# Modulation steps, zeroed row tables and row numbers moved in a two-layer decoder kernel

## The chip, the core and the metric

The kernel runs on one core of a Trainium2 chip. The metric is device microseconds (us) of one execution, lower is better. Before the change the median of three runs is 1539.92 us (1537.89 to 1541.11).

The core has five engines with queues of their own: TensorE (PE, matmuls), VectorE (DVE), ScalarE (ACT), GpSimd (POOL) and SyncE (SP, which here only issues DMA transfers). They run side by side and wait for each other through semaphores; each engine takes its own instructions in order.

## What is computed

A trunk of two decoder layers on 256 tokens of width 1024, in float32. Each layer is a mixer of three branches, merged by gates, and then a channel mixer: a dense SwiGLU in layer 0, a top-2-of-8 expert SwiGLU in layer 1. A conditioning vector c gives six modulation sections (adaLN) per layer. Cut to what matters here:

```python
c_act = silu(c)
for l in range(2):
    sh1, sc1, g1, sh2, sc2, g2 = split(c_act @ ada_w[l] + ada_b[l], 6)
    h = rmsnorm(x, norm_mix_w[l]) * (1 + sc1) + sh1
    a_b, a_c, a_h, b_q, b_f, b_i, b_g, c_u, c_v, gate_a, gate_b, gate_c = split(h @ w_in[l])
    y_a = short_conv_mixer(a_b, a_c, a_h) @ w_br_a[l]
    y_b = hgrn2_mixer(b_q, b_f, b_i, b_g) @ w_br_b[l]
    y_c = (c_u * causal_mix(rmsnorm(c_v))) @ w_br_c[l]
    merged = sigmoid(gate_a)*y_a + sigmoid(gate_b)*y_b + sigmoid(gate_c)*y_c
    x = x + g1 * (merged @ w_o[l])
    h = rmsnorm(x, norm_ffn_w[l]) * (1 + sc2) + sh2
    x = x + g2 * (swiglu(h) if l == 0 else top2_expert_swiglu(h))
return rmsnorm(x, final_norm_w)
```

Section 2 of a layer, which the change moves, is g1.

## The kernel before

**Weights as pieces.** All weights are read once, as pieces of 512 KB ([128 x 1024] float32). `dense_pieces` (L177) writes down their order, with the adaLN pieces strewn between those for matmuls. SP issues one load per piece (L497) into `raw`, a ring of 11 slots. The loop waits, before each load, until the piece 11 places earlier has left its slot, and it waits in order: a load that may not start holds all that stand behind it.

**Split pieces.** A piece for a matmul (`split` in the list) is cut into a high and a low part, so that three PE passes give float32 accuracy. ACT copies the high part (L1215, `split<-raw`), DVE subtracts it from the piece and keeps the low part (L1450 in the dense stages, in `low_parts`; L1947 for experts), and this frees the slot. The parts lie in `split`, a ring of 6. PE takes 24 matmuls for a dense piece (L667). ACT makes its high parts up to 5 pieces ahead (`AHEAD`), DVE its low parts at the places where the program calls `low_parts(n)` or `lows_beside(unit)` between its other work.

**adaLN pieces.** A modulation section is a product of a vector with a 1024 x 1024 matrix. DVE makes it: eight steps `product(s, k)` (L1513), one per piece, add into `adacc` (L1525 for k = 0, L1528 for the others), and each frees a slot of `raw`. PE sums over partitions later.

**The mixer on DVE** (`mixer`, L1719). In layer 1 it begins with the norm, `modulate`, and the steps k = 0 to 3 of section 2 (L1722 to L1724). In both layers, further down, come the mixing of v (four instructions, L1794), a wait for ACT's copy of u, u's product (L1802), two low parts, the steps k = 4 to 7 of section 2 (`ada_part(0, range(4, KD))`, L1812), the gated g (L1707), two reciprocals of the deviation of the heads (L1816, L1818; ACT's root stands before them, ACT L1233), two `o` products (L1823, L1824), four steps with the head norm (L1831), and then the branches. Branch c needs u's product only after branch a.

**Zeroed row tables.** The experts of layer 1 read their tokens from DRAM tables, `token_rows` (x) and `expert_rows` (y), whose rows must be zero ahead of that. `ZERO_BLOCKS` (L44) lists 16 blocks of 512 KB, 11 of x and 5 of y; `ZERO_AT` (L248) says behind which piece SP stores each (L512), from `sc`, a buffer of scores that POOL clears (L610) once layer 1's scores are no longer used (`s_zero`). Before, the 16 stores stand behind every second split piece of layer 1's branches. When all have landed (`s_fill`), POOL stores one last row of 4 KB (`s_yst`). POOL also clears `sc` at the start and after layer 0's scores are used (`s_sc`); DVE's `keep_scores` (L1689) waits for that before it writes the first scores of a layer (L1700).

**Row numbers.** In item 0 of the experts DVE works through 66 pieces with `item` (L2087). At the pieces of `ROUTE_AT` (L95) it also computes to which table row each token goes (`row_numbers` L2017, ten small instructions; `early_rows` L2045; `last_gates` L2061). POOL then scatters the token rows by four indirect stores.

Of the kernel before, what the change touches and what calls it, by code (L numbers as in the profile page):

```python
# [13 lines left out]
P = 128  # L14
# [12 lines left out]
KD = D // P  # L27
# [13 lines left out]
XROWS = CAP + -(-MAXI * CAP // P) * P  # L41
YFIRST = (NE - 1) * CAP
YROWS = YFIRST + -(-((MAXI - NE + 1) * CAP + 1) // P) * P
ZERO_BLOCKS = [("x", r) for r in range(CAP, XROWS, P)] + [("y", r) for r in range(YFIRST, YROWS, P)]  # L44


COLS = {n: 512 * c for c, n in enumerate(["ab", "ac", "ah", "q", "f", "i", "g", "u", "v"])}
# [44 lines left out]
G_END = [16, 16, 32, 32, 40, 44]  # L92
TURN_AT = {20: (0, 1), 36: (2, 3), HID: (4,)}
TURNED = [20, 20, 36, 36, HID]
ROUTE_AT = [8, 16, 24, 32]  # L95
GATHER_AT = HID + 8
FINAL = [[slice(0, D)], [slice(0, D // 2), slice(D // 2, D)]]
LAST_TURN = 2
# [146 lines left out]
WIDE = 64  # L245
MORE_AT = len(START) + 3
ADA_DONE = {s: START_ADA + KD * n for n, s in enumerate(s for s in ADA_ORDER if s != 1)}
ZERO_AT = {SPLIT_POS[NSPLIT - 4 * (3 * len(BRANCHES) + 2) + 8 + 2 * n]: b for n, b in enumerate(ZERO_BLOCKS)}  # L248
FFN_END = SIGNAL["ffn", NF - 1][2]
assert len(SPLIT_POS) == NSPLIT and len(ADA_POS) == NADA * KD - len(DIRECT)  # L250


def emptied(plan, upto, who):

    return sum(1 for _, w in plan[:upto + 1] if w == who)


def program(nc, x, c, ada_w, ada_b, norm_mix_w, norm_ffn_w, w_in, conv_w, lb_logits, hgrn_norm_w,
# [3 lines left out]
    with ExitStack() as ctx:  # L262
# [3 lines left out]
        def sem(name):  # L266
            return ctx.enter_context(nc.semaphore(name))
# [150 lines left out]
        s_fr = sem("final_reciprocal")  # L418
        s_items = sem("items_ready")
        s_prob = sem("top2_prob_ready")  # L420
        s_zero = sem("zero_rows_ready")
        s_fill = sem("dram_rows_zeroed")
        s_idx = sem("row_indices_ready")
        s_xst = sem("token_rows_scattered")
# [49 lines left out]
        def _(sp):  # L474
# [17 lines left out]
            for pos, (_, name, l, row, col, cols) in enumerate(PIECES):  # L492
                if pos >= RAW:
                    released(pos - RAW)
                k = PIECE // cols
                src = tensors[name][l, row:row + k * P, col:col + cols].rearrange("(k p) n -> p k n", p=P)
                sp.dma_start(raw[:, pos % RAW, :].rearrange("p (k n) -> p k n", k=k), src) \  # L497
                    .then_inc(s_raw[pos % RAW], 16)
                if pos in WHOLE_AT:
                    for n in WHOLE_AT[pos]:  # L500
                        if n == 0:
                            sp.wait_ge(s_rows, 1)
                        src = w_in[0, 0:512, COLS[START_GROUPS[n // 2]] + 256 * (n % 2):COLS[START_GROUPS[n // 2]] + 256 * (n % 2 + 1)]
                        sp.dma_start(whole(n).rearrange("p (k n) -> p k n", k=4), src.rearrange("(k p) n -> p k n", p=P)) \
                            .then_inc(s_whole[n], 16)
                if pos == MORE_AT:
                    for dst, more in more_small:
                        sp.dma_start(dst, more).then_inc(s_more, 16)
                if pos in ZERO_AT:
                    sp.wait_ge(s_zero, 1)  # L510
                    table, row = ZERO_AT[pos]
                    sp.dma_start({"x": xrows, "y": yrows}[table][row:row + P, :], scf[:, 0:D]).then_inc(s_fill, 16)  # L512

# [62 lines left out]
        def _(pool):  # L576
# [29 lines left out]
            pool.memset(sc[:, :, :, :], 0.0).then_inc(s_sc, 1)  # L606
            pool.wait_ge(s_ev, EVENT_AT["down1"] + 1)
            pool.memset(work[:, 4:6, :], 0.0).then_inc(s_cleared, 1)
            pool.wait_ge(s_ev, EVENT_AT[(1, "o")] + 1)
            pool.memset(sc[:, :, :, :], 0.0).then_inc(s_zero, 1)  # L610
            pool.wait_ge(s_zero, 1)
            pool.wait_ge(s_fill, 16 * len(ZERO_BLOCKS))
            pool.dma_start(yrows[YROWS - 1:YROWS, :], scf[0:1, 0:D]).then_inc(s_yst, 16)
            pool.memset(stored[:, :], 0.0).then_inc(s_ye, 1)
# [818 lines left out]
        def _(dve):  # L1433
# [7 lines left out]
            def settle():  # L1441
                dve.wait_ge(s_v, step[0])
# [19 lines left out]
            def lows_beside(key):  # L1462
                low_parts(SIGNAL[key][2] + (2 if key in START_UNITS else AHEAD - 1))
# [49 lines left out]
            def product(s, k):  # L1513

                n = ADA_DONE[s] - KD + k
                pos = ADA_POS[n]
                dve.wait_ge(s_raw[pos % RAW], 16 * (pos // RAW + 1))
                acc = scale_acc if s % 6 == 4 else adacc[:, :]
                if k == 0:
                    if s > 1 and s % 6 != 4:  # L1520
                        last = [t for t in ADA_ORDER if t != 1 and t % 6 != 4]
                        last = last[last.index(s) - 1]
                        dve.wait_ge(*((s_unit, SIGNAL["mod", last][1]) if last in DOWN_ADA else
                                      (s_ev, EVENT_AT[("ada", last) if last else ("half", 1)] + 1)))
                    TS(acc, raw[:, pos % RAW, :], cact[:, 0:1], None, ALU.mult).then_inc(s_afree, 1)  # L1525
                else:
                    dve.wait_ge(s_afree, n)
                    STT(acc, raw[:, pos % RAW, :], cact[:, k:k + 1], acc, ALU.mult, ALU.add).then_inc(s_afree, 1)  # L1528
# [160 lines left out]
            def keep_scores(l, j):  # L1689
                banks = event((l, "lev", j))  # L1690
                if j == 0:
                    dve.wait_ge(s_sc, l + 1)
                else:
                    dve.wait_ge(s_eD, emptied(EVENTS, EVENT_AT[(l, "lev", j - 1)], "D"))
                if j == NLEV - 1:
                    ins = dve.tensor_copy(sc[:, 2, :, :].rearrange("p h t -> p (h t)"), banks[0][:, :])
                else:
                    m = masks[:, j:j + 1, :].to_broadcast([P, HB, P])
                    for tt in range(TT):
                        ins = dve.copy_predicated(sc[:, tt, :, :], m, banks[tt][:, :].rearrange("p (h t) -> p h t", h=HB))  # L1700
                ins.then_inc(s_eD, 1)

            def gated(l, g, j, dst):

                bank = unit((l, g, j))
                dve.wait_ge(s_sig, SIG0[l] + {"q": 0, "g": 2}[g] + j + 1)
                TTN(half(dst, j), sig[:, j, :], bank[:, :], ALU.mult).then_inc(s_uD, 1)  # L1707
# [11 lines left out]
            def mixer(l):  # L1719
                if l:  # L1720
                    norm(l, 0)
                    modulate(DOWN_ADA[0])  # L1722
                    for k in range(4):
                        product(6 * l + 2, k)  # L1724
                else:
                    start_norm()
                    low_parts(4)
# [70 lines left out]
                        link(ins)  # L1798
                ins.then_inc(s_eD, 1)
                dve.wait_ge(s_eD, emptied(EVENTS, EVENT_AT[(l, "sgu")], "D"))  # L1800
                dve.wait_ge(s_uA, emptied(UNITS, UNIT_AT[(l, "u", 1)], "A"))
                TTN(UB, UB, YB, ALU.mult).then_inc(s_y, 1)  # L1802
                lows_beside((l, "u", 1))

                def ada_part(n, ks):

                    gates = SIGNAL[(l, "gate" + BRANCHES[n], 0)][2] - 2
                    for k in ks:
                        if n:
                            low_parts(gates + k + 1)  # L1810
                        product(6 * l + 2 + n, k)
                ada_part(0, range(4, KD))  # L1812

                gated(l, "g", 0, GS)
                dve.wait_ge(s_eA, emptied(EVENTS, EVENT_AT[(l, "ostat")], "A"))
# [1 line left out]
                low_parts(SIGNAL[l, "g", 0][2] + AHEAD)  # L1817
                link(dve.reciprocal(half(OSD, 1), half(OSD, 1)))  # L1818
                gated(l, "g", 1, GS)
                settle()  # L1820
                dve.wait_ge(s_y, 3 * l + 2)
                banks = event((l, "o"))
# [355 lines left out]
```

## Time and profile before

| what | value |
|---|---|
| median of 3 runs (lowest, highest) | 1539.92 us (1537.89, 1541.11) |
| profiled execution, its own time | 1537.35 us |
| its span, mean granted clock of PE | 1535.6 us, 0.996 |
| PE busy, and PE's weight loads | 1514.2 us (99%), 1366.9 us (89%) |
| DVE busy | 1297.6 us (85%) |
| ACT busy | 958.8 us (62%) |
| POOL busy | 31.8 us (2%) |
| DMA moved, mean rate | 471.01 MB, 307 GB/s |
| read from and written to memory | 454.69 MB, 15.21 MB |

The time of an execution is the device's own; the span goes from the first to the last record of the profile and is 1.75 us shorter. Busy time counts an engine's instructions where they overlap only once. All times in the rows below are us from the start of the span. In a timeline, `x4` is a run of four such instructions, and a bracket at its end tells how long the engine was idle before it, and what ended that.

### The profile page before, as it was taken

What the parts mean: (1) busy time and instruction counts of PE and PEld (TensorE: products, weight loads), DVE (VectorE), ACT (ScalarE), POOL (GpSimd) and SP (SyncE); (2) the same over time, 40 slices, a digit from 0 to 9 for tenths busy, and PEclk for the clock granted to TensorE, in tenths of its full rate; (3) what the DMA queues carried; (4) which work ended last, traced back from release to release, by engine and by line L of the source; (5) the groups of instructions that cost most, each with busy time, mean ns of one, the idle gap of its engine ahead of it and who ended that gap; (6) DMA issues with size and microseconds to landing.
All of it is one profiled execution on the core that took longest, in us unless ns stands there. A gap on an engine that the chain in (4) does not pass through costs nothing. (4 is left out here: it accounts for less than half of the span.)

```text
span 1535.6 us, 26186 instructions
## 1 busy us (share of the span) xinstructions
PE 1514.2 (99%) x9449; PEld 1366.9 (89%) x9449; DVE 1297.6 (85%) x1492; ACT 958.8 (62%) x1103; POOL 31.8 (2%) x46
## 2 busy tenths in 40 slices
PE   8999999999999999999999999999999999999997
PEld 7999999999999999999988888888888888888886
DVE  7996888787774797878699999999999999999998
ACT  3535444544534534544388788888878888788785
POOL 0000000000000000000010000000000000000100
PEclk9999999999999999999999999999999999999999
DMA  9943789388984643979479999999999999999993
GB/s 348 334 145 125 259 274 315 110 278 283 326 310 133 206 137 110 343 285 369 170 268 395 410 394 408 391 365 408 367 383 390 364 411 363 389 376 376 411 393 145
DMA packets 228897, 471.01 MB, mean 307 GB/s; under 512 B 16156, under 2 KB 130004, under 8 KB 228820
## 3 DMA queue, kind: packets, MB, share of 16 engines
q1 hardware_dynamic: 225056, 457.27, 82.0%
q0 software_dynamic: 3488, 12.59, 2.1%
q8 instruction: 51, 0.84, 0.2%
q14 instruction: 26, 0.21, 0.0%
q10 hardware_dynamic: 276, 0.09, 0.0%
HBM read 454.69 MB, written 15.21 MB: 306 GB/s over the span
## 5 line engine op out<-in xcount | busy, mean ns | idle before, releaser
L1215 ACT ACTIVATE split<-raw 128x1024 fp32r<-128x1024 f32 x750 | 783.8, 1061 | 368.4 <-PE psU L667 172.7
L1947 DVE TENSOR_TENSOR split<-raw,split 128x1024 fp32r<-128x1024 f32 x528 | 617.1, 1220 | 22.7 <-ACT split L1215 10.8
L667 PE MATMUL psU<-split,yS 128*128 128x512 f32 x2112 | 484.9, 390 | 0.2 <-DVE split L1947 0.2
L667 PE MATMUL psU<-hS,split 128*128 128x256 f32 x3840 | 471.9, 284 | 7.4 <-DVE split L1450 4.8
L667 PEld LDWEIGHTS psU<-hS,split 128*128 128x128 f32 x3840 | 465.0, 192 | 10.4 <-issue 7.0
L667 PEld LDWEIGHTS psU<-split,yS 128*128 128x128 f32 x2112 | 395.0, 188 | 82.0 <-DVE split L1947 0.8
L1450 DVE TENSOR_TENSOR split<-raw,split 128x1024 fp32r<-128x1024 f32 x222 | 264.3, 1219 | 63.6 <-ACT split L1215 63.2
L667 PE MATMUL psA<-split,hidE 128*128 128x512 f32 x1056 | 246.0, 392 | 0.0
L667 PEld LDWEIGHTS psA<-split,hidE 128*128 128x128 f32 x1056 | 196.4, 188 | 40.2
L1528 DVE SCALAR_TENSOR_TENSOR adacc<-raw,cact,adacc 128x1024 f32<-128x1024 f32 x56 | 71.8, 1282 | 3.9 <-DVE adacc L1528 0.5
L667 PE MATMUL psU<-yS,split 128*128 128x256 f32 x576 | 70.1, 283 | 0.0
L667 PEld LDWEIGHTS psU<-yS,split 128*128 128x128 f32 x576 | 69.6, 192 | 0.0
L667 PE MATMUL psA<-hid_hi,split 128*128 128x256 f32 x352 | 63.9, 284 | 0.3 <-DVE mod L1536 0.3
L667 PEld LDWEIGHTS psA<-hid_hi,split 128*128 128x128 f32 x352 | 55.0, 192 | 0.5 <-DVE mod L1536 0.5
L667 PE MATMUL psU<-split,hS 128*128 128x512 f32 x192 | 45.1, 392 | 0.0
L2103 DVE TENSOR_TENSOR hidE<-psA,hidE 128x512 fp32r<-128x512 f32 (+1 forms) x48 | 29.5, 642 | 14.9 <-ACT hidE L1215 14.9
L667 PEld LDWEIGHTS psU<-split,hS 128*128 128x128 f32 x192 | 35.6, 188 | 7.2
L667 PE MATMUL psA<-hid,split 128*128 128x256 f32 x128 | 36.2, 283 | 0.0
L1215 ACT ACTIVATE hidE<-psA 128x512 fp32r<-128x512 f32 (+1 forms) x48 | 25.2, 559 | 17.2 <-PE psA L1116 17.2
L1324 ACT ACTIVATE sig<-psU 128x512 f32<-128x512 f32 x24 | 14.1, 589 | 34.2 <-PE psU L667 25.0
L2096 DVE TENSOR_TENSOR sig<-sig,psU 128x512 f32<-128x512 f32 (+1 forms) x48 | 29.3, 638 | 6.6 <-PE psU L667 6.6
L667 PE MATMUL psA<-work 128*128 128x128 f32 x272 | 33.3, 275 | 0.0
(256 smaller groups left out, 845.8 us busy)
## 6 DMA issues: line engine op xcount, KB each, us to landing
raw<-in_moe_w_dram SPq DMA_DIRECT2D x496, 512.0 KB, 5.9
raw<-in_w_in_dram SPq DMA_DIRECT2D x116, 512.0 KB, 5.5
raw<-in_ada_w_dram SPq DMA_DIRECT2D x96, 512.0 KB, 7.5
raw<-in_ffn_w_dram SPq DMA_DIRECT2D x66, 512.0 KB, 7.1
raw<-in_moe_w_dram SPq DMA_DIRECT2D x64, 256.0 KB, 6.0
raw<-in_w_o_dram SPq DMA_DIRECT2D x16, 512.0 KB, 8.7
token_rows<-sc SPq DMA_DIRECT2D x11, 512.0 KB, 9.6
raw<-in_w_br_a_dram SPq DMA_DIRECT2D x8, 512.0 KB, 9.8
```

Of the source, the lines that this page charges most:

```text
L667: return pe.matmul(o, a, b, start=start, stop=stop, skip_group_check=True)
L1215: return act.activation(o, i, ACT.Copy)
L1324: act.activation(sig[:, j, :], bank[:, :], ACT.Sigmoid).then_inc(s_uA, 1)
L1450: TTN(split[:, n % SPL, 1, :], raw[:, SPLIT_POS[n] % RAW, :], split[:, n % SPL, 0, :].bitcast(F32), ALU.subtract).then_inc(s_lo, 1)
L1528: STT(acc, raw[:, pos % RAW, :], cact[:, k:k + 1], acc, ALU.mult, ALU.add).then_inc(s_afree, 1)
L1947: TTN(split[:, slot, 1, :], raw[:, (RAW0 + n) % RAW, :], split[:, slot, 0, :].bitcast(F32), ALU.subtract).then_inc(s_lo, 1)
L2096: TTN(sig[0:CAP, 2 + g % 2, 0:width], s, three, ALU.mult).then_inc(s_hrow, 1)
L2103: TTN(h_lo, T_BANKS[g % 2][:, 0:len(tiles) * CAP], h_hi.bitcast(F32), ALU.subtract).then_inc(s_hlo, 1)
```

## The change

Three things move; PE's and ACT's instructions and their order stay.

1. The 16 zero stores go from layer 1's branches to the end of layer 0's dense channel mixer: y's five behind the last gate and up pieces (every second split piece from number 110), x's eleven behind pieces of the down projection. They are fed from the clearing of `sc` after layer 0, so POOL's third clearing goes. DVE's first score copy of layer 1 now waits until all 16 and the small store have landed, since it overwrites `sc`.
2. On DVE the steps k = 4 to 7 of section 2 go ahead of u's product, with two low parts between them; a call of `low_parts` takes their old place, another one comes ahead of the `o` products. At the start of layer 1 two low parts go between the steps k = 0 to 3.
3. The row numbers of item 0 are computed four pieces later, `early_rows` two pieces later.

```diff
-ZERO_BLOCKS = [("x", r) for r in range(CAP, XROWS, P)] + [("y", r) for r in range(YFIRST, YROWS, P)]
+ZERO_BLOCKS = [("y", r) for r in range(YFIRST, YROWS, P)] + [("x", r) for r in range(CAP, XROWS, P)]
...
-ROUTE_AT = [8, 16, 24, 32]
+ROUTE_AT = [12, 18, 24, 32]
...
-ZERO_AT = {SPLIT_POS[NSPLIT - 4 * (3 * len(BRANCHES) + 2) + 8 + 2 * n]: b for n, b in enumerate(ZERO_BLOCKS)}
 FFN_END = SIGNAL["ffn", NF - 1][2]
+FILL_FROM = FFN_END - 10
+ZERO_AT = {SPLIT_POS[FILL_FROM + 2 * n]: b for n, b in enumerate(ZERO_BLOCKS)}
...
                 if pos in ZERO_AT:
-                    sp.wait_ge(s_zero, 1)
+                    sp.wait_ge(s_sc, 2)
                     table, row = ZERO_AT[pos]
...
             pool.memset(work[:, 4:6, :], 0.0).then_inc(s_cleared, 1)
-            pool.wait_ge(s_ev, EVENT_AT[(1, "o")] + 1)
-            pool.memset(sc[:, :, :, :], 0.0).then_inc(s_zero, 1)
-            pool.wait_ge(s_zero, 1)
             pool.wait_ge(s_fill, 16 * len(ZERO_BLOCKS))
             pool.dma_start(yrows[YROWS - 1:YROWS, :], scf[0:1, 0:D]).then_inc(s_yst, 16)
...
                 if j == 0:
                     dve.wait_ge(s_sc, l + 1)
+                    if l:
+                        dve.wait_ge(s_fill, 16 * len(ZERO_BLOCKS))
+                        dve.wait_ge(s_yst, 16)
...
                     for k in range(4):
                         product(6 * l + 2, k)
+                        if k % 2 == 0:
+                            low_parts(SIGNAL[l, "f", 0][2] + 3 + k // 2)
...
                 dve.wait_ge(s_eD, emptied(EVENTS, EVENT_AT[(l, "sgu")], "D"))
+                for k in range(4, KD):
+                    product(6 * l + 2, k)
+                    if k == 5:
+                        lows_beside((l, "u", 1))
                 dve.wait_ge(s_uA, emptied(UNITS, UNIT_AT[(l, "u", 1)], "A"))
                 TTN(UB, UB, YB, ALU.mult).then_inc(s_y, 1)
...
-                ada_part(0, range(4, KD))
+                low_parts(SIGNAL[l, "g", 0][2] + AHEAD - 1)
...
                 gated(l, "g", 1, GS)
+                low_parts(SIGNAL[l, "g", 1][2] + SPL)
```

How the instructions stand, at three places. Behind a name stand its destination, its sources and the shape. DVE in layer 0 around u's product, before (L1794 the mixing of v, L1802 u's product, L1450 a low part, L1528 a modulation step, L1816 and L1818 the reciprocals, L1823 the first `o` product):

```order
L1794 SCALAR_TENSOR_TENSOR work<-psA,vecs,sgub 128x256 x4
L1802 TENSOR_TENSOR work<-work 128x1024
L1450 TENSOR_TENSOR split<-raw,split 128x1024 x2
L1528 SCALAR_TENSOR_TENSOR adacc<-raw,cact,adacc 128x1024 x4
L1450 TENSOR_TENSOR split<-raw,split 128x1024 x2
L1707 TENSOR_TENSOR work<-sig,psU 128x512
L1816 RECIPROCAL work<-work 128x512
L1450 TENSOR_TENSOR split<-raw,split 128x1024
L1818 RECIPROCAL work<-work 128x512
L1450 TENSOR_TENSOR split<-raw,split 128x1024
L1707 TENSOR_TENSOR work<-sig,psU 128x512
L1823 TENSOR_TENSOR work<-work,psA 128x512
```

The same place in the changed kernel (now L1796, L1808, L1447, L1525, L1822, L1824, L1830; layer 1 has the same order):

```order
L1796 SCALAR_TENSOR_TENSOR work<-psA,vecs,sgub 128x256 x4
L1525 SCALAR_TENSOR_TENSOR adacc<-raw,cact,adacc 128x1024 x2
L1447 TENSOR_TENSOR split<-raw,split 128x1024 x2
L1525 SCALAR_TENSOR_TENSOR adacc<-raw,cact,adacc 128x1024 x2
L1808 TENSOR_TENSOR work<-work 128x1024
L1447 TENSOR_TENSOR split<-raw,split 128x1024 x2
...
L1822 RECIPROCAL work<-work 128x512
L1447 TENSOR_TENSOR split<-raw,split 128x1024
L1824 RECIPROCAL work<-work 128x512
L1447 TENSOR_TENSOR split<-raw,split 128x1024
...
L1447 TENSOR_TENSOR split<-raw,split 128x1024 x2
L1830 TENSOR_TENSOR work<-work,psA 128x512
```

Four modulation steps and two low parts stand ahead of u's product now, none behind it, and two low parts more come ahead of the first `o` product. At the start of layer 1, DVE before, from `modulate` on:

```order
L1536 TENSOR_TENSOR mod<-psU,vecs 128x8
L1525 TENSOR_SCALAR adacc<-raw,cact 128x1024
L1528 SCALAR_TENSOR_TENSOR adacc<-raw,cact,adacc 128x1024 x3
L1730 MEMSET work 128x1024
L1450 TENSOR_TENSOR split<-raw,split 128x1024 x2
```

And in the changed kernel:

```order
L1533 TENSOR_TENSOR mod<-psU,vecs 128x8
L1522 TENSOR_SCALAR adacc<-raw,cact 128x1024
L1447 TENSOR_TENSOR split<-raw,split 128x1024
L1525 SCALAR_TENSOR_TENSOR adacc<-raw,cact,adacc 128x1024 x2
L1447 TENSOR_TENSOR split<-raw,split 128x1024
L1525 SCALAR_TENSOR_TENSOR adacc<-raw,cact,adacc 128x1024
L1732 MEMSET work 128x1024
```

The two low parts stand between the steps instead of behind the memset. SP in layer 1's branches before, where branch c's last gate pieces and its weights are loaded (the first row is the load issued at 661.97 in the profile):

```order
L497 DMA raw<-in_w_in_dram 128x4x256
L512 DMA token_rows<-sc 128x1024
L497 DMA raw<-in_ada_w_dram 128x1024
L497 DMA raw<-in_w_in_dram 128x4x256
L497 DMA raw<-in_ada_w_dram 128x1024
L497 DMA raw<-in_w_br_c_dram 128x4x256
L512 DMA token_rows<-sc 128x1024
L497 DMA raw<-in_w_br_c_dram 128x4x256 x2
L512 DMA token_rows<-sc 128x1024
```

In the changed kernel no store is left there; they stand among the loads of gate and up and of the down projection:

```order
L497 DMA raw<-in_ffn_w_dram 128x4x256 x3
L512 DMA expert_rows<-sc 128x1024
L497 DMA raw<-in_ffn_w_dram 128x4x256
L497 DMA raw<-in_ada_w_dram 128x1024 x2
L497 DMA raw<-in_ffn_w_dram 128x4x256
L512 DMA expert_rows<-sc 128x1024
L497 DMA raw<-in_ffn_w_dram 128x4x256 x2
...
L497 DMA raw<-in_ffn_w_dram 128x1024
L512 DMA token_rows<-sc 128x1024
L497 DMA raw<-in_ada_w_dram 128x1024
L497 DMA raw<-in_ffn_w_dram 128x1024 x2
```

One store follows every second split piece, as before, but behind loads of layer 0.

## Rows read from the trace of the kernel before

**Rows 1.** PE's waits, whole span: engine, line, waited for; us, times, longest.
```profile
PE psU L667 <- DVE split L1450: 4.8, 5, 1.2
```

**Rows 2.** Timeline of PE at its waits: start, us, instruction, count, idle before.
```profile
168.74 11.74 PE L667 MATMUL psU<-hS,split 128*128 128x256 f32 x96 [1.23 <-DVE split L1450]
...
378.03 34.80 PE L667 MATMUL psU<-hS,split 128*128 128x256 f32 x288
...
414.37 11.75 PE L667 MATMUL psU<-hS,split 128*128 128x256 f32 x96
...
510.89 4.30 PE L667 MATMUL psU<-hS,split 128*128 128x256 f32 x34 [0.90 <-DVE split L1450]
...
636.12 4.06 PE L667 MATMUL psU<-hS,split 128*128 128x256 f32 x32 [1.24 <-DVE split L1450]
...
673.03 2.15 PE L667 MATMUL psU<-hS,split 128*128 128x256 f32 x16 [0.35 <-DVE split L1450]
...
708.87 6.35 PE L667 MATMUL psU<-hS,split 128*128 128x256 f32 x51 [1.06 <-DVE split L1450]
...
789.79 2.58 PE L667 MATMUL psU<-split,yS 128*128 128x512 f32 x10 [0.23 <-DVE split L1947]
```

**Rows 3.** Costliest groups of the page: count, busy us, mean ns, idle before.
```profile
L667 PE MATMUL psU<-hS,split 128*128 128x256 f32 x3840 | 471.9, 284 | 7.4 <-DVE split L1450 4.8
```

**Rows 4.** Timeline of DVE in layer 0 around u's product.
```profile
143.51 1.23 DVE L1802 TENSOR_TENSOR work<-work 128x1024 f32<-128x1024 f32 x1 [7.47 <-ACT work L1215]
...
146.92 5.44 DVE L1528 SCALAR_TENSOR_TENSOR adacc<-raw,cact,adacc 128x1024 f32<-128x1024 f32 x4
...
155.16 3.34 DVE L1816 RECIPROCAL work<-work 128x512 f32<-128x512 f32 x1
...
167.38 4.62 DVE L1450 TENSOR_TENSOR split<-raw,split 128x1024 fp32r<-128x1024 f32 x4
```

**Rows 5.** Timeline of ACT there: the roots that the reciprocals take.
```profile
150.48 1.27 ACT L1233 ACTIVATE work<-psA,eps 128x512 f32<-128x512 f32 x2
```

**Rows 6.** Timeline of DVE at the start of layer 1.
```profile
504.53 4.06 DVE L1528 SCALAR_TENSOR_TENSOR adacc<-raw,cact,adacc 128x1024 f32<-128x1024 f32 x3
...
509.58 2.29 DVE L1450 TENSOR_TENSOR split<-raw,split 128x1024 fp32r<-128x1024 f32 x2
```

**Rows 7.** Timeline of ACT at the start of layer 1.
```profile
501.82 2.94 ACT L1215 ACTIVATE split<-raw 128x1024 fp32r<-128x1024 f32 x3
```

**Rows 8.** Timeline of SP's issues in the branches, layer 0 (first) and 1.
```profile
194.59 0.37 SPq L497 DMA_DIRECT2D raw<-in_w_in_dram  x1
...
661.97 0.38 SPq L497 DMA_DIRECT2D raw<-in_w_in_dram  x1
...
668.88 4.56 SPq L512 DMA_DIRECT2D token_rows<-sc  x1
```

**Rows 9.** Timeline of ACT: the high parts of those two loads.
```profile
198.25 1.06 ACT L1215 ACTIVATE split<-raw 128x1024 fp32r<-128x1024 f32 x1 [5.09 <-DMA raw<-in_w_in_dram]
...
668.00 1.06 ACT L1215 ACTIVATE split<-raw 128x1024 fp32r<-128x1024 f32 x1 [7.46 <-DMA raw<-in_w_in_dram]
```

**Rows 10.** Timeline of DVE in layer 1, behind that high part.
```profile
670.52 1.23 DVE L1839 TENSOR_TENSOR yS<-work,yS 128x1024 fp32r<-128x1024 f32 x1 [4.42 <-ACT yS L1215]
```

**Rows 11.** Stretches: us; PE, PEld, DVE, ACT, POOL busy (x); clock, DMA share, GB/s.
```profile
378.00:432.00 54.00, 53.70 (x448) 53.52 (x448) 40.20 (x53) 25.87 (x39) 0.00 (x0) 1.00 0.78 267
432.00:492.00 60.00, 60.00 (x495) 59.73 (x494) 34.44 (x34) 22.78 (x24) 1.07 (x1) 1.00 0.77 274
```

**Rows 12.** Timeline of DVE: last gate and up low parts, layer 1's first score copy.
```profile
406.70 4.62 DVE L1450 TENSOR_TENSOR split<-raw,split 128x1024 fp32r<-128x1024 f32 x4
...
530.22 1.36 DVE L1700 COPY_PREDICATED sc<-masks,psA 128x512 f32<-128x512 uint8 x2 [1.76 <-PE psA L667]
```

**Rows 13.** Timeline of POOL: the clearing ahead of its small store.
```profile
490.93 1.81 POOL L608 MEMSET work<- 128x2048 f32 x1 [352.46 <-PE psA L667]
```

**Rows 14.** ACT's waits from 786 to 850, item 0 of the experts.
```profile
ACT split L1215 <- DMA raw<-in_moe_w_dram: 9.5, 25, 1.4
```

More of the change, by code:

```diff
@@ L420, in program @@
         s_prob = sem("top2_prob_ready")
-        s_zero = sem("zero_rows_ready")
         s_fill = sem("dram_rows_zeroed")
```

## The prediction

> **What bounds the kernel now.** I read the busy shares first, then TensorE's waits, its timeline at those waits, and there the timelines of the engines that it waited for. TensorE (PE) is busy 1514.2 of the span's 1535.6 us, so what this change can gain lies in the 21.4 us in which PE idles. The list of its waits [rows 1] shows which part is within reach: five waits for a low part by VectorE (DVE), 4.8 us in all. The timeline places them [rows 2]: 168.74 in layer 0; 510.89, 636.12, 673.03 and 708.87 in layer 1. Item 0 of the experts has one more, 0.23 at 789.79.
>
> A wait costs more than its gap. In the unbroken row of 288 matmuls [rows 2] one starts every 0.120 us ((34.80 − 0.284) / 287), while one lasts 0.284 [rows 3]; successive ones overlap by 0.164, so a gap of g delays the stream by g + 0.164. The five delay it by 1.39, 1.06, 1.40, 0.51 and 1.22: **5.6 us**. The forecast is how much of that goes, less what the moved work costs elsewhere. One piece of 24 matmuls is 24 × 0.120 = 2.88 us of PE; I use that for when the next low part is wanted.
>
> **Part 1: u's product, both layers.** In layer 0 DVE idles 7.47 us until 143.51, waiting for ScalarE's (ACT's) copy of u; only behind that product come four modulation steps, 5.44 us, then low parts and two reciprocals, and the low part that stalls PE starts at 167.38 [rows 4]. After the change the four steps and a row of two low parts (5.44 + 2.29 = 7.7 us; such a row of two is in [rows 6]) fill the idle time from 136.04. That overshoots it by 0.3 us, and u's product comes about that much later, at most one instruction (1.3) if a low part's input is late; who needs it next is ACT, for branch c, around the load of 194.59 [rows 8]. What then limits DVE is ACT's root, which the reciprocals take: it ends at 150.48 + 1.27 = 151.75 [rows 5], against the first reciprocal's 155.16. So the chain moves up by 3.4 us, and the stalling low part, ready at 167.38 + 1.22 = 168.6 before, is ready at 165.2 or earlier; PE wants it at 168.74 − 1.39 = 167.35. Two low parts also pass ahead of the o products there, which adds time to spare that I don't count. What is late next is its neighbour, 1.1 us behind it, and that is wanted 2.88 later. SP's loads into the slots that the four steps free are released earlier too. Layer 1 runs the same code: 1.39 and 1.40. Bounds for each: 0 (the stall moves to a neighbour, or ACT is late) and 1.4; I take 1.4, since 2.1 us are to spare.
>
> **Part 2: start of layer 1.** Three modulation steps start at 504.53, a memset follows, and two low parts start only at 509.58 [rows 6], though ACT had the high parts of all three pieces at 504.76 [rows 7]. With one low part ahead of the three steps and one behind two of them, the first is ready at 504.53 + 1.2 = 505.7 rather than 510.7, the second at 505.7 + 2 × 1.35 + 1.1 = 509.5. PE wants them at 510.89 − 1.06 = 509.83 and 2.88 later. The third step and the memset come two low parts later; the sum of the work is the same, so what stands behind it starts as before. Gain 1.06, bounds 0 and 1.06.
>
> **Part 3: the zero rows leave layer 1's branches.** Sixteen stores of 512 KB stand in SP's queue there, one right behind the load issued at 661.97 (the order above). ACT waits for that load until 668.00, 7.46 us [rows 9], so the load took 6.0; layer 0's same load, with no store, went from 194.59 to 198.25 in 3.7 [rows 8, 9]. Behind the late high part on ACT stands the copy that DVE needs for the branch's product: DVE idles 4.42 us until 670.52 [rows 10], and its next low part is the one that PE misses at 673.03. 708.87 is the same pattern one branch later. Layer 0 has no stall at either place, so I take both: 0.51 + 1.22 = 1.73, bounds 0 and 1.73. POOL's clearing of the buffer goes too; PE waited for none of it.
>
> The stores now run beside the last gate and up pieces and the down projection. Their cover is idle DMA time, 22% of 54 us and 23% of 60: 11.9 + 13.8 = 25.7 us [rows 11]. At these stretches' rate when busy, 267 / 0.78 = 342 GB/s, one store takes 1.53 us and sixteen 24.5: they fit, barely. Each pushes back the loads behind it. The last piece of gate and up has five ahead of it, 7.7 us; its low part is ready at 406.70 + 4.62 = 411.3 [rows 12] and wanted at 414.37 + 72 × 0.120 = 423.0 [rows 2]: 11.7 to spare. Behind that PE sets the pace (busy 60.00 of 60.00 us [rows 11]) and the loads run further ahead. Cost 0; without that lead, at most 7.7 in gate and up. SP's new wait asks for a clearing that is done in layer 0: nothing.
>
> DVE's new wait, ahead of the score copy at 530.22 [rows 12], asks for all stores and POOL's small one of 4 KB. Queued behind it are all of DVE's low parts, so PE would stop with it. The last store now stands ahead of the last loads of the down projection, which PE has used up by 492, and POOL reaches its small one behind a clearing that ends at 490.93 + 1.81 = 492.74 [rows 13]: 37 us are left for it to land, while loads 128 times as large took 3.7 to 6.0. Cost 0; otherwise, what it lands later than 530.
>
> **Part 4: row numbers four pieces later.** Ten small steps delay a low part and PE by 0.23 + 0.16 = 0.39 at 789.79 [rows 2]. That time is handed to a stretch that waits for loads: ACT 25 times, 9.5 us, from 786 to 850 [rows 14]. I take 0. Bounds: +0.4, and −1.4, ACT's longest wait for a load there [rows 14], if POOL's scatter of rows, which moves four pieces on with the numbers, meets loads that are needed sooner.
> A rule speaks against this part. The Trainium skill, "DMA: Bandwidth & Descriptors", section "Queues, rings and completion order", says that each DMA engine takes turns, a packet at a time, between the queues that have work for it. By it POOL's scatter takes its share from SP's loads wherever it falls, and the whole would come to 4.2 rather than 5.6; the trace agrees that ACT waits for loads there, but does not show that later ones have less time to spare.
>
> **Sum.** 1.39 + 1.40 + 1.06 + 1.73 + 0 = 5.6 us off the profiled execution's 1537.35: 1531.8. That execution lies 2.57 under the median of the runs, 1539.92, so I forecast **1534.3**.
>
> **Rivals.**
> (A) The stores did not cause the stalls at 673.03 and 708.87. For: no load of layer 1's branches is seen without stores near it. Against: layer 0's 3.7 us. Gain 3.85: 1536.1.
> (B) u's two stalls only move to the pieces beside them. For: those have little more time to spare, and their inputs are not replayed exactly. Against: 2.1 us. Gain 2.8: 1537.1.
> (C) Nothing measurable: PE's time is handed on to the experts' waits for loads [rows 14]. Against: loads run ahead of PE by the ring's eleven slots and are released by DVE, so they move up with it. About 1539.5.
> (D) Slower: each store in gate and up holds the loads longer than 1.53 us. PE stalls from 11.7 / 5 = 2.3 each; from (11.7 + 5.6) / 5 = 3.5 the gain is gone. At 4.56, the longest that SP stood at a store [rows 8], it loses 5 × 4.56 − 11.7 = 11.1: 1545.4. Against: that is time in which SP waited behind full queues, and here 25.7 us are idle.
> (E) The later scatter costs the 1.4 of part 4: 1535.7.
>
> **How the numbers follow.** Forecast 0.56, A 0.11, B 0.12, C 0.09, D 0.06, E 0.06. About 0.2%, 3.1 us, is what a measurement of this kernel can tell from no change. Forecast, A and E are faster by more: 0.73. B and C lie within: 0.21. D is slower: 0.06. The range goes from 1531.0 (part 4's 0.4, and the runs' own spread below their median, 2.0, with a little over) to 1539.0, which takes in A, B and E, and of C the half that is a partial gain. D and the rest of C are left out.
>
> **What would show it.** Right: no wait of PE for a dense low part at the five places; the first reciprocal directly behind ACT's root; ACT's 7.46 us back to layer 0's 5.1 [rows 9]; no new wait of PE from 378 to 492. Wrong: waits for low parts in the last gate and up pieces (D); the two stalls in the branches still there (A); stalls one piece on (B); the five gone, and longer waits for loads from 786 on (C, E); DVE waiting ahead of the score copy (part 3's last point).

## The result, and the profile after

The changed kernel takes 1529.35 us, the median of 8 runs (1527.92 to 1535.06); 8 runs of the kernel before have a median of 1537.71. The ratio is 0.995, 95% interval 0.9936 to 0.9965: faster, by 8.4 us between the medians. That is the way that was forecast, but the forecast was 5.6 us and 1534.3, and 1529.35 lies below its range. The profiled execution took 1528.13 us, span 1526.2, mean granted clock 0.998; before, 1537.35 and 0.996.

The page's busy times and PE's waits in the changed kernel, to be held against [rows 1]:

```profile
PE 1509.5 (99%) x9449; PEld 1363.4 (89%) x9449; DVE 1297.7 (85%) x1492; ACT 958.4 (63%) x1103; POOL 29.3 (2%) x45
```
```profile
PE psU L1001 <- DMA merged<-in_c_dram: 3.5, 1, 3.5
PE psU L664 <- DVE hS L1652: 2.6, 1, 2.6
PE psA L664 <- DVE adacc L1589: 1.0, 2, 0.7
```

No wait for a dense low part is left: 4.8 us have become nothing, and what stands there now is the start-up and the hand-over of the norm. PE is busy 4.7 us less with the same 9449 matmuls. The gaps themselves do not explain that, since a PE that waits is not busy; only the overlap that each of the five stalls also costs does, 5 × 0.164 = 0.8 us. Most of the rest is the clock (below).

**u's product.** The timeline of VectorE in layer 0, against [rows 4]:

```profile
136.06 2.67 DVE L1525 SCALAR_TENSOR_TENSOR adacc<-raw,cact,adacc 128x1024 f32<-128x1024 f32 x2
...
140.92 2.67 DVE L1525 SCALAR_TENSOR_TENSOR adacc<-raw,cact,adacc 128x1024 f32<-128x1024 f32 x2
143.51 1.22 DVE L1808 TENSOR_TENSOR work<-work 128x1024 f32<-128x1024 f32 x1
...
151.76 3.35 DVE L1822 RECIPROCAL work<-work 128x512 f32<-128x512 f32 x1 [1.82 <-ACT work L1230]
...
161.04 2.35 DVE L1447 TENSOR_TENSOR split<-raw,split 128x1024 fp32r<-128x1024 f32 x2
```

The four steps and two low parts fill the idle time exactly: u's product starts at 143.51, as before. The first reciprocal starts at 151.76, 3.4 us earlier, and now waits for ACT's root, as forecast. The low part that stalled PE is ready at 161.04 + 1.22 = 162.3, wanted at 167.35.

**Start of layer 1**, against [rows 6]; VectorE's two low parts among the steps:

```profile
502.86 1.22 DVE L1447 TENSOR_TENSOR split<-raw,split 128x1024 fp32r<-128x1024 f32 x1
...
506.58 1.22 DVE L1447 TENSOR_TENSOR split<-raw,split 128x1024 fp32r<-128x1024 f32 x1
```

**The stores.** Stretches of the last gate and up pieces and of the down projection, against [rows 11]:

```profile
378.00:432.00 54.00, 53.69 (x449) 53.52 (x449) 38.84 (x47) 26.17 (x37) 0.00 (x0) 1.00 0.96 348
432.00:490.00 58.00, 58.00 (x480) 57.81 (x479) 32.65 (x33) 21.62 (x23) 0.56 (x1) 1.00 0.91 339
```

The DMA engines are nearly full, 0.96 and 0.91 where it was 0.78 and 0.77, and PE loses nothing: 53.69 busy of 54, as before, and 58.00 of 58. POOL's small store is issued long ahead of the score copy, for which DVE waits only for PE:

```profile
489.44 1.80 POOL L608 MEMSET work<- 128x2048 f32 x1 [350.99 <-PE psA L664]
491.19 0.72 POOL L610 DMA_DIRECT2D expert_rows<-sc  x1
```
```profile
527.60 1.36 DVE L1700 COPY_PREDICATED sc<-masks,psA 128x512 f32<-128x512 uint8 x2 [1.76 <-PE psA L664]
```

**The loads in the branches.** ScalarE's high parts behind the load of branch c in layer 0 and 1 and of branch b in layer 1, against [rows 9]; then SP's issues of the last two:

```profile
197.09 1.06 ACT L1212 ACTIVATE split<-raw 128x1024 fp32r<-128x1024 f32 x1 [5.40 <-DMA raw<-in_w_in_dram]
...
663.33 1.06 ACT L1212 ACTIVATE split<-raw 128x1024 fp32r<-128x1024 f32 x1 [6.85 <-DMA raw<-in_w_in_dram]
...
697.61 1.06 ACT L1212 ACTIVATE split<-raw 128x1024 fp32r<-128x1024 f32 x1 [4.79 <-DMA raw<-in_w_in_dram]
```
```profile
657.90 0.37 SPq L497 DMA_DIRECT2D raw<-in_w_in_dram  x1
...
693.80 0.37 SPq L497 DMA_DIRECT2D raw<-in_w_in_dram  x1
```

Branch b's load and high part before:

```profile
698.44 0.38 SPq L497 DMA_DIRECT2D raw<-in_w_in_dram  x1
```
```profile
703.84 1.06 ACT L1215 ACTIVATE split<-raw 128x1024 fp32r<-128x1024 f32 x1 [2.46 <-DMA raw<-in_w_in_dram]
```

Branch b's load took 5.4 us before (703.84 − 698.44) and now takes 3.8 (697.61 − 693.80), about what branch c's takes in layer 0. Branch c's in layer 1 still takes 5.4 where it took 6.0, though no store is near: only 0.6 of its 2.3 extra us went with the stores. So one of the prediction's signs of being right did not come: ACT's wait of 7.46 us there is 6.85 now and not 5.1.

**The clock.** What the prediction did not look at lies in layer 1's second norm. Three runs of matmuls of PE there, before:

```profile
758.37 2.74 PE L667 MATMUL psA<-ones,adacc 128*128 128x1 f32 x16
760.97 2.80 PE L1029 MATMUL psU<-ident,xT 128*128 128x128 f32 x12
763.57 1.91 PE L667 MATMUL psU<-sgub,ones 128*128 128x256 f32 x4
```

The same three in the changed kernel:

```profile
752.45 1.84 PE L664 MATMUL psA<-ones,adacc 128*128 128x1 f32 x16
754.15 1.51 PE L1026 MATMUL psU<-ident,xT 128*128 128x128 f32 x12
755.50 1.03 PE L664 MATMUL psU<-sgub,ones 128*128 128x256 f32 x4
```

Stretches with the granted clock (the number ahead of the DMA share), before and after:

```profile
758.00:766.00 8.00, 8.00 (x40) 7.59 (x38) 6.67 (x19) 4.71 (x12) 0.58 (x1) 0.57 0.21 68
```
```profile
752.00:760.00 8.00, 8.00 (x66) 7.50 (x65) 6.89 (x22) 4.93 (x12) 0.58 (x1) 1.00 0.20 68
```

Before, PE ran at 1.2 GHz for most of 8 us and did 40 matmuls there; after, at 2.4 GHz, 66. The three runs took 7.45 us before and 4.38 after: 3.07 us. So the 9.2 us between the two profiled executions are 5.6 of stalls, 3.1 of clock, 0.4 of item 0's waits (0.39 and 0.32 before, one of 0.30 after), and 0.1 to 0.2 elsewhere.

### The profile page after: what moved, and what is told of

Its sections match the earlier page's. It is cut to its first block, busy times and chain, and to the rows that moved or that the text cites. A ratio compares the mean times of both kernels' runs of the same rounds, so it can differ in the third digit from the quotient of the medians.

```text
span 1526.2 us, 26183 instructions
## 1 busy us (share of the span) xinstructions
PE 1509.5 (99%) x9449; PEld 1363.4 (89%) x9449; DVE 1297.7 (85%) x1492; ACT 958.4 (63%) x1103; POOL 29.3 (2%) x45
## 4 chain that ended last, share of the span: by engine, by line
PE 94%; DVE 3%; DMA 1%; ACT 0%; issue 0%; SPq 0%; DVEq 0%; ACTq 0%
PE psU L664 68%; PE psA L664 24%; DMA raw<-in_ada_w_dram 1%; DVE split L1954 1%; PE psA L1113 1%; PE psU L1073 0%; PE psU L1026 0%; ACT split L1212 0%; SPq L497 0%; DVE work L1474 0%; DVE work L1484 0%; DVE adacc L1586 0%; DVE adacc L1589 0%; DVE merged L1611 0%; DVE masks L1489 0%
## 5 line engine op out<-in xcount | busy, mean ns | idle before, releaser
L1447 DVE TENSOR_TENSOR split<-raw,split 128x1024 fp32r<-128x1024 f32 x222 | 265.0, 1219 | 68.1 <-ACT split L1212 67.4
L1525 DVE SCALAR_TENSOR_TENSOR adacc<-raw,cact,adacc 128x1024 f32<-128x1024 f32 x56 | 71.8, 1282 | 3.6 <-DVE adacc L1525 0.5
```

Source lines behind the costliest of these rows:

```text
L1447: TTN(split[:, n % SPL, 1, :], raw[:, SPLIT_POS[n] % RAW, :], split[:, n % SPL, 0, :].bitcast(F32), ALU.subtract).then_inc(s_lo, 1)
```

## The experiments

The first question was where the 3 surplus us come from: a stroke of luck, or the change itself. Each run has its mean granted clock beside its time, and that clock differs between runs of one kernel: 0.992 to 0.998 in 88 further runs of the kernel before, 1534.42 to 1543.18 us. So besides ratios I compare runs of equal clock, and read each profile for the stalls.

**VectorE's moves alone**, `e1_dve_moves`: of the diff above only the edits in `mixer`.

```diff
+                for k in range(4, KD):
+                    product(6 * l + 2, k)
...
+                        if k % 2 == 0:
+                            low_parts(SIGNAL[l, "f", 0][2] + 3 + k // 2)
```

> Only the moves on VectorE (u's product in both layers, start of layer 1); stores and row numbers as before. Theory 1 (the five stalls by their sum, the rest of the measured gain is TensorE's clock, which falls by chance): the stalls at 168, 510 and 636 go, those at 673 and 708 (0.51 + 1.22 us) stay, gain 3.85 us, ratio 0.9975; whether the norm stage of layer 1 (around 755) runs at 1.2 GHz differs from run to run. Theory 2 (the clock falls in layer 1's norm stage because TensorE was stalled in the branches before it): the fall stays, since two of three stalls stay; gain 3.85 in every run. Theory 3 (the surplus comes from the row numbers): 3.85, and a fall of the clock in every run.

Measured: 0.9979 (0.9967 to 0.999). The stalls at 168, 510 and 636 are gone; PE's waits for dense low parts from 160 to 760:

```profile
PE psU L667 <- DVE split L1450: 0.9, 1, 0.9
```

That one wait is branch b's stall, a delay of 1.01 us; the one of branch c is missing too, though the stores are still there. At an equal clock of 0.996 it is 1533.9 us (3 runs) against 1537.2 (22 runs of before): 3.4 us, against theory 1's 3.85. The clock fell in the norm stage of this profile, and over 12 runs it was 0.993 to 0.998: not in every run alike, against theory 2.

**The stores alone**, `e2_stores`:

```diff
+FILL_FROM = FFN_END - 10
+ZERO_AT = {SPLIT_POS[FILL_FROM + 2 * n]: b for n, b in enumerate(ZERO_BLOCKS)}
...
-            pool.memset(sc[:, :, :, :], 0.0).then_inc(s_zero, 1)
```

> Only the zero stores moved. Theory 1: the stalls at 673 and 708 go, gain 1.73 us, ratio 0.9989, no stall from 378 to 492. Theory 2: a further 2.8 us where the norm stage keeps the clock, if these two stalls are what lowers it: gain 4.5, ratio 0.997. Rival A of the prediction (the stores did not cause these stalls): gain 0, both stalls stay.

Measured: 0.9976 (0.9965 to 0.9987), 3.7 us. Both stalls of the branches are gone, the other three remain, in PE's waits of the same stretch:

```profile
PE psU L664 <- DVE split L1447: 3.4, 3, 1.2
```

At an equal clock of 0.997 it is 1533.5 (6 runs) against 1535.3 (17 runs of before): 1.8 us, theory 1's 1.73. The rest of the 3.7 is clock, 0.9965 in the mean of its runs against 0.9951. Rival A falls for branch b; for branch c the runs further down leave it open.

**The row numbers alone**, `e3_route`:

```diff
-ROUTE_AT = [8, 16, 24, 32]
+ROUTE_AT = [12, 18, 24, 32]
```

> Only the row numbers moved. Theory 1: the stalls of 0.39 at 789 and 0.32 at 842 go or are replaced by one near 803 (0.30): gain 0.4 us, not told from 0. Theory 3 (the surplus of the whole change comes from here): gain 2 to 3 us, ratio 0.998 or less. Rival E: loss of up to 1.4 us.

Measured: 0.9997 (0.9985 to 1.001). The stalls at 789 and 842 are gone, one of 0.30 at 810 has come. Theory 3 falls. The clock did not fall in the second norm of layer 1 in this profile, but did in that of layer 0 (291 to 296).

**Everything but the row numbers**, `e4_no_route` (the whole diff without the line of `ROUTE_AT`).

> The whole change without the row numbers. Theory 1: gain 5.6 us plus what the clock happens to give, ratio 0.9964 against runs of before at an equal clock; all five stalls gone, 789 and 842 still there. Theory 2: gain 8.4 us, ratio 0.9945, clock kept in the norm stage in every run. Theory 3: gain 5.6 us at most, and the clock falls as before.

Measured: 0.994 (0.9924 to 0.9956), 1528.85 us. Item 0's waits are back:

```profile
781.96 15.26 PE L664 MATMUL psU<-split,yS 128*128 128x512 f32 x66 [0.20 <-DVE split L1954]
835.43 0.44 PE L1113 MATMUL psA<-ident,sig 128*128 128x128 f32 x2 [0.50 <-DVE sig L2103]
```

All five stalls are gone and yet the clock fell in this profile's norm stage (0.72 from 752 to 758): theory 2 falls. What was left to ask is whether the stores have to do with the clock.

**The changed kernel again**, `f1_after_again`, no edit.

> The changed kernel itself, for the clock of its runs beside the others on one chip. Theory C1 (where the zero stores stand in the branches, TensorE's clock falls more often in the norm stage behind them): mean granted clock about 0.9965, time at 0.998 about 1528.2 us, ratio 0.994 to 0.995. Theory C2 (the clock falls by chance, whatever the kernel): the four kernels of this call have the same mean clock within 0.0005.

Measured: 0.9966 (0.9952 to 0.9981), 1530.65 us, with runs from 1528.03 at 0.998 to 1535.47 at 0.992. Its profile, 1529.45 us, has the fall that the first lacked:

```profile
754.00:758.00 4.00, 4.00 (x19) 3.73 (x19) 3.90 (x10) 2.47 (x7) 0.58 (x1) 0.57 0.32 131
```

Over its 20 runs the changed kernel has a mean clock of 0.9955, the kernel before 0.9951 over 88. Theory C1 is not borne out for it: the first eight runs were drawn well.

**The stores in layer 0's branches**, `f2_layer0_branches`:

```diff
-FILL_FROM = FFN_END - 10
+FILL_FROM = SIGNAL[0, "wo", 3][2] - 4 * (3 * len(BRANCHES) + 2) + 8
```

> The changed kernel with the 16 stores behind the same pieces of layer 0's branches. If a store behind a load makes that load 2.3 us later wherever it stands: the loads like the one of 194.59 take about 6 us instead of 3.7, and the low parts that had 1.62 and 0.48 us to spare come late: new stalls of PE near 203 (0.5) and 238 (1.2 to 1.8), 1.7 to 2.3 us slower than the changed kernel. If the stores were not the cause (rival A): no stall there, same time. Theory C1: mean clock 0.9955, with falls in layer 0's norm stage near 290; C2: as the others.

Measured: 0.9961 (0.9948 to 0.9975). A stall of 1.35 us appears in layer 0, at the place that corresponds to 708.87. Below it stand the load of branch b and the high part that waits for it:

```profile
240.26 9.94 PE L664 MATMUL psU<-hS,split 128*128 128x256 f32 x81 [1.19 <-DVE split L1447]
```
```profile
229.70 0.38 SPq L497 DMA_DIRECT2D raw<-in_w_in_dram  x1
```
```profile
235.23 1.06 ACT L1212 ACTIVATE split<-raw 128x1024 fp32r<-128x1024 f32 x1 [2.33 <-DMA raw<-in_w_in_dram]
```

That load takes 5.5 us; in the changed kernel, without the stores, the same load of layer 0 takes 3.9. In layer 1 branch b's load takes 4.9 to 5.8 us in the six profiles of kernels with stores there and 3.8 to 4.1 in the eight without. Near 203, at branch c, no stall appears: its load takes 4.4 us, where the other 13 profiles have 3.7 to 4.2, and not the 6 that was expected. So the stores do delay branch b's load, in either layer, and branch c's hardly. At a clock of 0.997 this is 1530.7 (7 runs) against 1529.5 (6 runs of the changed kernel): 1.3 us slower.

**The stores behind every piece**, `f3_every_piece`:

```diff
-FILL_FROM = FFN_END - 10
-ZERO_AT = {SPLIT_POS[FILL_FROM + 2 * n]: b for n, b in enumerate(ZERO_BLOCKS)}
+FILL_FROM = FFN_END - 18
+ZERO_AT = {SPLIT_POS[FILL_FROM + n]: b for n, b in enumerate(ZERO_BLOCKS)}
```

> The changed kernel with the 16 stores behind 16 successive gate and up pieces (numbers 102 to 117), which measures what a store costs the loads behind it. By the prediction's 1.53 us each: 24.5 us ahead of the last piece against 11.7 to spare, a loss of 12.8; at 1.28 each 8.8; if a store held the loads 4.56 us (rival D), over 50. If idle DMA time hides them however close they stand: 0.

Measured: 0.9992 (0.9979 to 1.0005), 1536.04 us. One stall, 2.76 us:

```profile
402.14 10.12 PE L664 MATMUL psU<-hS,split 128*128 128x256 f32 x70 [2.60 <-DVE split L1447]
```

It strikes piece 112, which has ten stores ahead of it where the changed kernel has one, and there 3.0 us to spare (ready at 396.65, wanted at 399.66). Nine more stores cost 3.0 + 2.76 = 5.8 us, 0.64 each, and ACT's high part of that piece starts 5.7 us later (398.36 against 392.69). That is less than half of the 1.53 that I took, and far from rival D's 4.56. It need not be the price of a store by itself: idle DMA time can have taken up a part. The DMA engines ran full there:

```profile
360.00:400.00 40.00, 39.54 (x331) 39.34 (x329) 24.96 (x31) 14.55 (x23) 0.00 (x0) 1.00 1.03 388
```

In this stretch the kernel before, without stores, has a share of 0.86, and the changed kernel, with five of them, 0.92. At 388 GB/s a store's 512 KB take 1.35 us.

**The stores back in layer 1's branches**, `f4_branch_stores`: `e1_dve_moves` with the new `ROUTE_AT`.

> The changed kernel with the stores and POOL's clearing back in layer 1's branches. Stalls near 673 and 708 come back, together 1.0 to 1.8 us; at an equal clock 1.7 to 2.4 us slower than the changed kernel. Theory C1: mean clock about 0.995, so that in the median it is 3 to 4 us slower; C2: 1.7 slower in the median too.

Measured: 0.9981 (0.9968 to 0.9995), 1535.18 us. Branch b's stall is 2.67 us in this profile, branch c's does not return. The clock fell in both norms:

```profile
708.68 3.59 PE L667 MATMUL psU<-hS,split 128*128 128x256 f32 x28 [2.51 <-DVE split L1450]
```
```profile
288.00:295.00 7.00, 7.00 (x25) 6.10 (x26) 6.02 (x13) 4.14 (x8) 0.00 (x0) 0.51 0.02 6
...
759.00:766.00 7.00, 7.00 (x33) 6.64 (x32) 6.69 (x21) 4.73 (x11) 0.58 (x1) 0.51 0.24 75
```

**Where the clock falls.** In eight of the ten profiles so far it falls in one or both of the second norms (only the first of the changed kernel and `e2_stores` have none there), where PE sums modulation sections by two runs of 16 matmuls of one column each, 0.8 us apart. Single runs of 16 stand at other places, between matmuls of 256 columns (376.32 and 412.66 in the profile before, for example), and no profile shows a fall there. That suggested an edit.

**Wide sums**, `g1_wide_sums`, on the changed kernel:

```diff
-                    last = mm(bank[:, k:k + 1], acc[:, k * P:(k + 1) * P], ones[:, 0:1], True, True)
+                    last = mm(bank[:, k:k + WIDE], acc[:, k * P:(k + 1) * P], ones[:, 0:WIDE], True, True)
```

> The changed kernel, in which TensorE's sums of the modulation sections multiply with 64 columns of ones instead of one (column k of the result is written 64 wide and then covered by the next, so the output is the same; a matmul of 64 columns starts as often as one of 1, every 0.111 us in the trace). Theory C3 (the falls of the clock near 290 and 755, which make runs of one kernel differ, come from these stretches, in which the matmuls have one column): no falls there, mean clock of the runs 0.9970 or more against 0.9954, mean time 1529 us against 1531.2 for the changed kernel, floor unchanged at 1528. Theory C2 (falls have nothing to do with what PE does there): mean clock 0.9954 as before.

Measured: 0.9925 (0.9908 to 0.9941), 1527.99 us, all six runs at 0.997 or 0.998. Its sums in PE's timeline take nearly as long as with one column (1.84), and the stretches show that the clock stays up in both norms:

```profile
752.26 1.89 PE L664 MATMUL psA<-ones,adacc 128*128 128x64 f32 x16
```
```profile
288.00:296.00 8.00, 8.00 (x57) 7.42 (x57) 7.71 (x17) 5.12 (x11) 0.00 (x0) 1.00 0.01 4
...
752.00:760.00 8.00, 8.00 (x67) 7.51 (x67) 6.75 (x22) 5.12 (x12) 0.58 (x1) 1.00 0.18 68
```

**The kernel before, a second profile**, `g2_before_again`, no edit.

> The kernel before, a second profile: does it repeat the stalls of the first? Theory 1: 168, 510 and 636 repeat within 0.05 us (1.39, 1.06, 1.40), since DVE and ACT alone set them; those near 673, 708 and 736 hang on the landing of loads among stores and differ, between 1.0 and 2.7 us in all (1.73 in the first profile, 1.78 and 2.67 in two kernels with the same stores).

Measured: 1.39, 1.07 and 1.39 at the first three, as expected; 0.48 and 0.81 at branches c and b (0.51 and 1.22 in the first profile); a fall of the clock from 759 to 766 again.

**Wide sums on the kernel before**, `h1_before_wide`, and **on the changed kernel once more**, `h2_wide_again`: the edit of `g1_wide_sums` on either.

> The kernel before, and in it only the sums with 64 columns of ones instead of one. Theory C3 (the falls of the clock in the norm stages come from the one-column matmuls): mean clock of its runs 0.997, none below 0.995, mean time 1535.0 against 1537.9, ratio 0.998; no fall near 290 and 755 in the profile, the five stalls as before. Theory C2 (chance that the kernel does not touch; six good draws in the run before): mean clock 0.9954, ratio 1.000.

> The changed kernel with the wide sums once more. C3: runs again at 0.997 to 0.998, 1528.0 us, ratio 0.9935 to the kernel before. C2: a spread like the changed kernel's (1528 to 1535), mean clock 0.9954.

Measured: 0.9977 (0.9963 to 0.999), 1535.44 us, mean clock 0.9970, for the first; 0.9928 (0.9913 to 0.9944), 1528.40 us, six runs at 0.997 or 0.998, for the second. In the profile of the kernel before with wide sums:

```profile
288.00:296.00 8.00, 8.00 (x55) 7.41 (x55) 6.81 (x17) 4.28 (x9) 0.00 (x0) 1.00 0.11 36
...
758.00:766.00 8.00, 8.00 (x67) 7.49 (x65) 6.91 (x23) 4.87 (x12) 0.58 (x1) 1.00 0.22 68
```

C3 is borne out: over 12 runs the changed kernel with wide sums takes 1527.61 to 1529.24 us, where without them 20 runs took 1527.92 to 1535.47 (median 1529.87). It is the fastest version here. The edit widens every such sum and not only those in the norms, so it does not show which of them matter. One run in nine of `h1_before_wide` still had 0.995, so falls have other places as well. Of the five stalls, which were expected as before, `h1_before_wide` has four: branch c's is missing, and branch b's is 2.13 us.

## Why the prediction was right and wrong

**Parts 1 and 2, right.** 1.39 + 1.40 + 1.06 = 3.85 us of stalls went, for the reasons given, with more time to spare than I counted (5 us instead of 2.1 at u's product in layer 0). Rival B falls: no stall moved to a neighbour. These stalls repeat within 0.02 us in every profile that has them, since DVE and ACT alone set them.

**Part 3, right in sum, half wrong in its cause.** Branch b's stall stands in all six profiles of kernels with the stores in layer 1's branches (0.81 to 2.67 us, mean 1.54) and in none of the eight without; it moves to layer 0 with them. Branch c's stall, 0.51, stands only in the two profiles of the kernel before. It is missing without the stores (`e2_stores`) and with VectorE's moves (`e1_dve_moves`), but also in `e3_route` and `h1_before_wide`, which leave both as they were; so a single profile that lacks it does not show what removed it. Its load takes 6.0 us in the two profiles that have the stall and 5.5 and 5.4 in those two; over all profiles it takes 4.2 to 5.8 us without stores, 4.9 to 6.0 with them. The step that was wrong: that this load was late by 2.3 us because of the store behind it. "Layer 0 has no stall at either place" was no proof for it. Why this load is slower in layer 1 than the 3.7 of layer 0 stays open. That 1.73 fits the 1.8 of `e2_stores` all the same is luck: branch b's stall is larger in the mean than the 1.22 of the first profile, and branch c's comes in only some of them. That the stores are hidden in layer 0 was right; charging each with 1.53 us for the loads behind it was too much: 0.64 is what they were delayed by.

**Part 4, nearly right.** Taken at 0, within bounds of +0.4 and −1.4; item 0's waits are 0.34 to 1.07 us in six profiles with the old place and 0.30 to 0.33 in eight with the new one, so some 0.4 was gained. Rival E falls: no wait beside the later scatter is longer than 0.16 us. Of the rule of the Trainium skill ("DMA: Bandwidth & Descriptors", "Queues, rings and completion order") the runs show no cost here.

**The sum, where it failed**: "That execution lies 2.57 under the median of the runs, 1539.92, so I forecast 1534.3." The mechanism gives 3.85 + 1.7 + 0.4 = 6.0 us, and at equal clocks the kernels differ by 5.8 (1535.29 against 1529.45 at 0.997; 17 and 6 runs) and 6.7 (1534.77 against 1528.03 at 0.998; 3 and 5 runs). So 5.6 was a fair size for what the diff does. But the time of any one run also holds the falls of the clock, which the sum had no term for, though the table beside them had a mean clock of 0.996; the page's slices show no fall at all. What the runs show in its place are falls of the clock, one of which cost 3.1 us in the profile before, and which come in some runs and not in others. Two things followed. The median of three runs that I started from was itself 2.2 us above that of eight (1537.71). And the medians of eight differ by 8.4, not 6: the middle runs of the changed kernel had a clock of 0.997, and only two of the eight fell to 0.993 or below. The error of 4.95 us is 2.2 of the first and 2.8 of the rest, of which 0.4 are item 0 and most is clock. The range was made from the bounds of the terms, with 2.0 us below for the runs' spread; the runs of either kernel spread over 7 to 9 us.

**Rival C** (nothing measurable) falls: the gain was not handed on to the experts' waits. **Rival D** falls with f3.

What the runs do not settle is whether the change, and the position of the stores in it, has a part in the clock. The mean clocks of the two kernels are alike, 0.9955 (20 runs) and 0.9951 (88), but 11 of the 20 have 0.997 or more and only 20 of the 88; so over all these runs the medians differ by 8.1 us, the means by 7.0. `f3_every_piece` and `f4_branch_stores` have the lowest mean clocks, 0.9944 and 0.9946, `e2_stores` and `e4_no_route` high ones, 0.9965 and 0.9973, but the changed kernel itself had 0.9961 in one set of runs and 0.9950 in another.

## What to carry to other kernels

A stall of TensorE that repeats to 0.02 us in two profiles is set by the order of the engines and can be priced to 0.1 us; one that differs by a factor of three between profiles hangs on loads, and a single profile gives only one draw of it. Before a sum of small terms is set against a median, look at the clock of each run: here the spread that it makes in the times, 7 to 9 us, was as large as the whole change, and comparing runs of equal clock brought the parts and the whole into line. Where TensorE sums by matmuls of one column, try a wider moving side if the columns cost nothing: here it was worth 2.8 to 2.9 us in the mean, where the change brought 7.0, for one line.

## What was not expected of the hardware

The granted clock of TensorE fell from 2.4 to 1.2 GHz for some 3 to 7 us, in or right behind stretches where PE was busy without a break but with two runs of matmuls of one column (288 to 296, 752 to 766), behind a wait (42 to 46, behind PE's 2.6 us wait for the first norm; 402 to 407 in `f3_every_piece`, behind one of 2.60), and in the last 2 to 5 us of the span. It did not fall behind the wait of 2.51 at 708.68 in `f4_branch_stores`. Whether it fell in the norms differed between runs of one kernel. The page's slices, 38 us wide, hide it: they show 90% or more everywhere.

Stores of 512 KB between loads delayed the loads behind them by only 0.64 us each where the DMA engines stood at a busy share of 0.86 without them and ran full with them. At the 388 GB/s reached there the bytes of one store take 1.35 us; that idle time of the engines took up the rest is argued from these shares, not tested by itself.
